# Output projection, its norm, and the queries and scores split into steps in pairs of their own; VectorE's adds placed behind their own pair's steps

### What is the reference?

```python
for layer in range(2):
    h = deltanet_mixer(x, ...) if layer == 0 else dilated_mixer(x, ...)   # both end in ... @ w_out
    x = layer_norm(ALPHA * x + h, ln_mix_g[layer], ln_mix_b[layer])
    f = peer_ffn(x, ...)
    x = layer_norm(ALPHA * x + f, ln_ffn_g[layer], ln_ffn_b[layer])

def peer_ffn(x, w_query, sub_keys, u_tab, v_tab):        # per block of 128 tokens
    qh = (xb @ w_query).reshape(128, 8, 2, 128)
    sc = einsum('thcd,hckd->thck', qh, sub_keys)
    top_s, top_i = lax.top_k(sc, 16)
    cand = top_s[:, :, 0, :, None] + top_s[:, :, 1, None, :]
    best_s, pos = lax.top_k(cand, 16)                    # per token and head
    idx, gate = expert ids at pos, softmax(best_s)
    act = gelu(einsum('thkd,td->thk', u_tab[idx], xb))
    return einsum('thk,thkd->td', gate * act, v_tab[idx])
```

### What was edited?

The queries ("query") and the scores ("sc") of one quarter become two steps with places of their own. Places are pairs here: `SCORES_AT = ((0, 2), (4, 5), (15, 16))` where all stood in pairs 0, 4 and 16. At the end of groups 0 to 2, the output projection ("begun" and "finished"), the broadcast of the norm's rows ("spread"), the norm in three parts, the transposes ("mixed"), the queries and the scores stand in pairs 48 to 56, one step each; before, the whole projection stood in pair 50, the norm and the transposes in pair 53, and queries and scores in pair 56. The mixer's chain ends about one pair (delta rule) or two pairs (attention) earlier. VectorE adds pair i directly behind pair i's steps if they hold work of VectorE, and else behind the dots of pair i + 1, as all were before. The static costs that choose between VectorE and TensorE follow the new steps.

```diff
@@ -66,6 +66,9 @@
 
 
 
+VECTOR_STEPS = ("keys", "scaled", "grams", "started", "masked", "doubled", "values", "carried", "summed", "gated",
+                "normed", "mix_summed", "mix_scaled", "mix_shifted", "measured", "scaled_rows", "shifted", "top", "best", "gates", "experts", "shares", "rotated",
+                "soft", "out")
 SPLIT = ("keys", "grams", "masked", "doubled", "values", "carried", "summed")
 
 
...
@@ -165,8 +168,12 @@
             placed.append((at, st))
 
 
+    def put(pairs, steps):
+        for pair, st in zip(pairs, steps):
+            placed.append((pair / 2, st))
+
     for n in range(1, 4):
-        chain([("scores", g, n)], SCORES_AT[n - 1], SCORES_AT[n - 1])
+        put(SCORES_AT[n - 1], [("query", g, n), ("sc", g, n)])
     for n in range(1, 4):
         chain(choice_steps(g, n), 8 * n - 6.5 + 0.5 * (n == 1), 8 * n - 2.3)
     if g < 3:
...
@@ -178,9 +185,10 @@
             chain([(float(i == 0), st) for steps in places for i, st in enumerate(steps)], *DELTA_AT)
         else:
             chain(attend_steps(g - 1), *ATTEND_AT)
-        chain([(float(kind == "normed"), (kind, min(g, 1), (g + 1) % 2)) for kind in ("begun", "normed", "mixed")],
-              *MIXED_AT)
-        chain([("scores", g + 1, 0)] + choice_steps(g + 1, 0), *NEXT_AT)
+        put(MIXED_AT, [(kind, min(g, 1), (g + 1) % 2) for kind in
+                       ("begun", "finished", "spread", "mix_summed", "mix_scaled", "mix_shifted", "mixed")])
+        put(NEXT_SCORES, [("query", g + 1, 0), ("sc", g + 1, 0)])
+        chain(choice_steps(g + 1, 0), *NEXT_AT)
     out = [[] for _ in range(BATCHES)]
     for at, st in sorted(placed, key=lambda p: p[0]):
         out[int(2 * at)].append(st)
...
@@ -190,12 +198,13 @@
 
 
 
-SCORES_AT = (0.3, 2.0, 8.0)
+SCORES_AT = ((0, 2), (4, 5), (15, 16))
 NORM_AT = (0.4, 0.5, 1.0, 1.5)
-DELTA_AT = (2.6, 24.3)
-ATTEND_AT = (2.6, 25.0)
-MIXED_AT = (25.1, 26.6)
-NEXT_AT = (28.0, 30.4)
+DELTA_AT = (2.6, 23.8)
+ATTEND_AT = (2.6, 24.1)
+MIXED_AT = (48, 49, 50, 51, 52, 53, 54)
+NEXT_SCORES = (55, 56)
+NEXT_AT = (28.6, 30.1)
 
 
 
...
@@ -254,6 +263,12 @@
         return [(("x1T", a, b, n), 2 + n, 1) for n in range(2)]
     if kind == "scores":
         return [(("query", a, b), 4 + b % 2, 1), (("sc", a, b), 2 + b % 2, 1)]
+    if kind == "query":
+        return [((kind, a, b), 4 + b % 2, 1)]
+    if kind == "sc":
+        return [((kind, a, b), 2 + b % 2, 1)]
+    if kind == "spread":
+        return [(("gb", "mix", a, b, i), (2, 3, 6, 7)[i], 1) for i in range(4)]
     if kind == "x2":
         return [(("x2T", a, n), 2 + n, 1) for n in range(2)]
     if kind == "slice":
...
@@ -321,7 +336,9 @@
     "masked": (2.0, 0.0), "after_masked": (0.0, 1.5), "doubled": (2.0, 0.0), "after_doubled": (0.0, 1.5),
     "values": (1.2, 0.0), "after_values": (0.0, 2.7), "carried": (4.0, 0.0), "after_carried": (0.0, 4.4),
     "targets": (1.0, 0.0), "summed": (1.0, 0.0), "after_summed": (0.0, 1.5), "gated": (0.6, 2.5),
-    "begun": (14.0, 0.0), "finished": (7.0, 0.0), "normed": (3.8, 10.0), "mixed": (2.2, 0.0),
+    "begun": (7.0, 0.0), "finished": (7.0, 0.0), "normed": (3.8, 10.0),
+    "spread": (3.8, 0.0), "mix_summed": (0.0, 3.2), "mix_scaled": (0.0, 2.9), "mix_shifted": (0.0, 2.7),
+    "mixed": (2.2, 0.0),
     "x2": (2.2, 0.0), "slice": (7.2, 0.0), "rotated": (0.0, 0.9), "turned": (0.7, 0.0),
     "score": (1.0, 0.0), "soft": (0.0, 1.3), "pturn": (0.8, 0.0), "weigh": (1.1, 0.0), "out": (0.0, 0.6),
     "heads": (0.7, 0.0),
...
@@ -885,11 +904,12 @@
                 for n in range(2):
                     eng.wait_ge(*ps.taken("x1T", layer, t, n))
 
-            def scores(g, n):
-                t = g % 2
+            def query(g, n):
                 w = weights_here("query", g, n)
-                products(("query", g, n), [[(w[:, k, c * P:(c + 1) * P], xTb(k, t)) for k in range(KB)]
+                products(("query", g, n), [[(w[:, k, c * P:(c + 1) * P], xTb(k, g % 2)) for k in range(KB)]
                                            for c in range(4)])
+
+            def sc_products(g, n):
                 eng.wait_ge(sk_land, 16 * (4 * g + n + 1))
                 eng.wait_ge(*ps.taken("query", g, n))
                 products(("sc", g, n), [[(head(qhT, c), head(skb, c))] for c in range(4)])
...
@@ -975,8 +995,6 @@
                     gated(a, b)
                 elif kind == "begun":
                     half_mixed(a, b, 0)
-                    if a + b:
-                        half_mixed(a, b, 1)
                 elif kind == "finished":
                     half_mixed(a, b, 1)
                 elif kind == "normed":
...
@@ -1095,9 +1120,11 @@
                 s, t = n // 2, n % 2
                 copy_out(("z", n), zs[t][:, s * SLICE:(s + 1) * SLICE], func=ACT.Silu)
 
-            def scores(g, n):
+            def query_out(g, n):
+                copy_out(("query", g, n), qhT[:, :])
+
+            def sc_out(g, n):
                 turn = 4 * g + n
-                copy_out(("query", g, n), qhT[:, :])
                 if turn >= 2:
                     eng.wait_ge(idx_ready, 2 * (turn - 1))
                 copy_out(("sc", g, n), sc[:, (n % 2) * SLICE:(n % 2 + 1) * SLICE])
...
@@ -1402,7 +1434,7 @@
                 scaled_rows(t)
                 shifted(which, layer, t)
 
-            def normed(layer, t):
+            def mix_summed(layer, t):
                 for s in range(2):
                     eng.wait_ge(*ps.full("mix", layer, t, s))
                     xs = xtile(t)[:, s * SLICE:(s + 1) * SLICE]
...
@@ -1700,18 +1741,24 @@
                 tt(xtile(g % 2), acc[:, :], banks[:, 0:D], ALU.add).then_inc(sums_taken, 1)
                 eng.wait_ge(sums_taken, g + 1)
 
+            def works(steps):
+                return any(kind.removeprefix("after_") in VECTOR_STEPS and kind not in SPLIT for kind, _, _ in steps)
+
             for g in range(4):
-                for i, steps in enumerate(gather_steps(g)):
+                places = gather_steps(g)
+                for i, steps in enumerate(places):
                     dot_rows(g, i)
-                    if i:
-                        if i == 1 and g:
-                            summed_rows(g - 1)
+                    if i == 1 and g:
+                        summed_rows(g - 1)
+                    if i and not works(places[i - 1]):
                         add_rows(g, i - 1)
-                    elif g:
+                    elif i == 0 and g:
                         add_rows(g - 1, BATCHES - 1)
                         with_residual(g - 1)
                     for st in steps:
                         step(*st)
+                    if works(steps):
+                        add_rows(g, i)
             add_rows(3, BATCHES - 1)
             with_residual(3)
             summed_rows(3)
```

More of the change, by code:

```diff
@@ L385, in step_weights @@
         return [("query", a, b)]
+    if kind == "query":
+        return [(kind, a, b)]
     if kind == "slice":
@@ L690, in step_loads @@
                         small_loads()
-                if st[0] == "scores":
+                if st[0] in ("scores", "query"):
                     load_sub_keys(st[1], st[2])
@@ L988, in step @@
                 elif kind == "scores":
-                    scores(a, b)
+                    query(a, b)
+                    sc_products(a, b)
+                elif kind == "query":
+                    query(a, b)
+                elif kind == "sc":
+                    sc_products(a, b)
+                elif kind == "spread":
+                    norm_broadcast("mix", a, b)
                 elif kind == "x2":
@@ L1171, in step @@
                 elif kind == "scores":
-                    scores(a, b)
+                    query_out(a, b)
+                    sc_out(a, b)
+                elif kind == "query":
+                    query_out(a, b)
+                elif kind == "sc":
+                    sc_out(a, b)
                 elif kind == "gates":
@@ L1412, in normed @@
                     eng.wait_ge(*ps.taken("mix", layer, t, s))
-                layer_norm("mix", layer, t)
+                measured(t)
+            def normed(layer, t):
+                mix_summed(layer, t)
+                scaled_rows(t)
+                shifted("mix", layer, t)
             def top16(rows):
@@ L1570, in step @@
                     normed(a, b)
+                elif kind == "mix_summed":
+                    mix_summed(a, b)
+                elif kind == "mix_shifted":
+                    shifted("mix", a, b)
                 elif kind == "measured":
                     measured(b)
-                elif kind == "scaled_rows":
+                elif kind in ("scaled_rows", "mix_scaled"):
                     scaled_rows(b)
```

### Where does the old version spend its time?

How to read it: one execution, slowest core, us unless ns; L and a number is a source line. 1 busy time by engine, 2 the same in 40 slices (tenths; PEclk the granted TensorE clock), 3 DMA queues, 4 the chain that set the end, 5 groups by cost and what they waited for, 6 DMA issues and landing times. The chain is left out here.

```text
span 1869.4 us, 16257 instructions
## 1 busy us (share of the span) xinstructions
PE 1435.0 (77%) x4934; PEld 799.8 (43%) x4934; DVE 1345.1 (72%) x2938; ACT 526.0 (28%) x1422; POOL 635.3 (34%) x516
## 2 busy tenths in 40 slices
PE   8988846987986897588776798868769778666755
PEld 7766524554533453343333463444335444322211
DVE  3544368788887876686687786677678788888777
ACT  3211013332321321251162222143135233232321
POOL 0000032443443423333243342334234334444552
PEclk9989868998998999799987898979989899888876
DMA  5340299899999999999999999999999999999995
GB/s 203 118 180 1 74 388 369 357 392 412 399 390 422 400 424 424 422 403 426 423 408 418 377 418 423 425 397 399 423 424 412 422 394 422 418 412 419 417 421 246
DMA packets 86950, 688.16 MB, mean 368 GB/s; under 512 B 9664, under 2 KB 9920, under 8 KB 12624
## 3 DMA queue, kind: packets, MB, share of 16 engines
q0 software_dynamic: 73728, 536.90, 70.0%
q1 hardware_dynamic: 13136, 150.21, 19.4%
HBM read 686.03 MB, written 1.05 MB: 368 GB/s over the span
## 5 line engine op out<-in xcount | busy, mean ns | idle before, releaser
L717 POOL DMA_INDIRECT ring<-peer_uv,idx x512 | 635.1, 1240 | 1205.6 <-PE banks L1016 476.8
L1609 DVE CUSTOM_DVE_ANT_0 ring<-ring,x_rows 128x1024 f32<-128x1024 f32 x512 | 615.5, 1224 | 281.3 <-DMA ring<-peer_uv,idx 277.0
L1016 PE MATMUL banks<-ring,diag 128*128 128x512 f32 x1228 | 655.6, 682 | 203.1 <-ACT diag L1210 200.5
L1016 PEld LDWEIGHTS banks<-ring,diag 128*128 128x128 f32 x1228 | 251.8, 217 | 546.0 <-ACT diag L1210 286.8
L740 PE MATMUL banks<-wbuf,xT 128*128 128x512 f32 x640 | 299.7, 626 | 42.5 <-DMA wbuf<-attn_w_q 23.1
L1622 DVE SCALAR_TENSOR_TENSOR acc<-ring,wts,acc 128x1024 f32<-128x1024 f32 x201 | 257.9, 1283 | 7.4 <-ACT wts L1199 1.1
L1194 ACT ACTIVATE gel<-dots 128x2 f32<-128x2 f32 x256 | 51.8, 202 | 653.7 <-DVE dots L1609 653.3
L740 PEld LDWEIGHTS banks<-wbuf,xT 128*128 128x128 f32 x640 | 126.2, 201 | 202.3 <-issue 152.4
L740 PE MATMUL banks<-xT,wbuf 128*128 128x128 f32 (+1 forms) x1344 | 194.2, 306 | 2.9 <-DMA wbuf<-dn_w_in 1.4
L740 PEld LDWEIGHTS banks<-xT,wbuf 128*128 128x128 f32 x1344 | 182.7, 192 | 20.8 <-issue 11.3
L1042 ACT ACTIVATE arena<-banks 128x512 f32<-128x512 f32 (+2 forms) x128 | 75.4, 598 | 304.0 <-PE banks L740 219.8
(11 more groups left out here) (143 smaller groups left out, 933.3 us busy)
## 6 DMA issues: line engine op xcount, KB each, us to landing
wbuf<-shared_w_kv SPq DMA_DIRECT2D x24, 2048.0 KB, 12.1
wbuf<-peer_w_query SPq DMA_DIRECT2D x15, 2048.0 KB, 14.1
wbuf<-attn_w_q SPq DMA_DIRECT2D x12, 2048.0 KB, 11.6
wbuf<-dn_w_in SPq DMA_DIRECT2D x8, 2048.0 KB, 8.4
ring<-peer_uv,idx POOLq DMA_INDIRECT x512, 11.8
wbuf<-attn_w_out SPq DMA_DIRECT2D x4, 2048.0 KB, 11.8
ring<-dn_w_out SPq DMA_DIRECT2D x2, 2048.0 KB, 15.3
sub_keys_t<-peer_sub_keys SPq DMA_DIRECT2D x16, 256.0 KB, 7.9
```

The costliest lines, as they stand in the source:

```text
L717: eng.indirect_dma_start(row(q), None, uv_tab[g // 2], bass.IndirectOffsetOnAxis(ap=idx[:, at:at + 1], axis=0))\
L1016: ins = eng.matmul(banks[:, c * SLICE:(c + 1) * SLICE], lhsT=diag[:, at:at + P], rhs=row(q)[:, D + c * SLICE:D + (c + 1) * SLICE], start=f ...
L1609: eng.tensor_tensor_reduce(up, up, xtile(g % 2), 1.0, 0.0, ALU.mult, ALU.add, dots[:, k:k + 1]).then_inc(dotted, 1)
```

### What were the times without the change?

| what | value |
|---|---|
| median of 3 runs | 1873.11 us |
| profiled execution, its own time | 1871.19 us |
| span of its profile | 1869.4 us |
| PE / DVE / ACT / POOL busy | 77% / 72% / 28% / 34% |
| granted TensorE clock, mean | 0.884 |
| HBM read | 686.03 MB, 368 GB/s over the span |
| share of the gathers' queue, of the 16 DMA engines' span | 70.0% |
| share of the weights' queue | 19.4% |

### Faster or slower?

About level: a run takes 0.47% more time than it did.

The changed kernel takes 1882.93 us (median of 20 runs, 1878.73 to 1887.59) against 1874.03 us before in the same sessions (20 runs, 1863.86 to 1882.55). The ratio is 1.0047, with a 95% interval of 1.0036 to 1.0058: slower by 8.9 us.

The account below looks back on a forecast made before the run. Behind the opening the transfers were taken to bound the kernel. From 1873 us, 6 us were taken off for the group ends and 3 us for VectorE's earlier adds, giving 1864 us, with a range of 1849 to 1877 us.

Parts of the forecast that it names:

- the sum: Whole kernel: 1873 us less 6 us at the group ends and 3 us from VectorE's earlier adds, giving 1864 us.
- What bounds the kernel: Behind the opening, transfers bind at 424 GB/s; no byte moves, so time is won only where DMA engines ran short.
- The group ends win 6 us: Ends of groups 0 to 2: transfers fall short by 9.0 us together; two thirds, 6 us, would be won.
- VectorE's 5.8 us wait for the scores: End of group 1, before VectorE's first top-16: scores came late; the 5.8 us wait was expected to go.
- The longest wait for the next group's indices: End of group 1: GpSimd waited 5.1 us behind the chain of choices; this was expected to shrink.
- The early adds win 3 us: VectorE's adds free buffers a few us sooner; 3 us counted, in holes like the one at 320 us.
- The other side that the forecast named: Added VectorE work delays weights and TensorE's adds, squeezed chains deepen holes; about 1882 us, slower by over 0.5% at 0.13.
- The hole at 320 us: Group 0's delta rule: the deepest hole, 262 GB/s costing 7.6 us; squeezed chains might deepen it.

### Why was the prediction wrong?

The forecast was 1864 us, 9 us faster, with a range of 1849 to 1877 us; the kernel took 1882.93 us, 8.9 us slower than before (ratio 1.0047, 1.0036 to 1.0058). The main cause is a part of the change to which the sum gave no term: to make room for the group ends, that is for the projection, norm, transposes, queries and scores in pairs 48 to 56, the attention's chain of steps was made to end at 24.1 instead of 25.0, and that shifted its first half too. With this constant alone in the kernel before, the time was 1882.67 us against 1873.6 us, a ratio of 1.0054 (1.0035 to 1.0072). With the first half put back and everything else of the change kept, it was 1876.56 us against 1876.35 us, a ratio of 1.0001 (0.9982 to 1.0019).

- **What bounds the kernel: right.** The forecast said that time is only won or lost where the transfers run short of 424 GB/s. Busy times hardly moved (PE 1435.0 to 1435.8 us, VectorE 1345.1 to 1342.8 us), and the shortfall from 424 GB/s, 20 x (424 - r) / 424 us for a 20 us window at r GB/s and summed over all windows behind the opening, rose from 52.4 to 61.9 us, close to the 8.9 us by which the medians differ.
- **The group ends win 6 us: right in size.** With the steps in pairs 48 to 56 and the mixers' tails squeezed to make room, but all else as before, the kernel took 1868.64 us against 1876.35 us, a ratio of 0.9967 (0.9951 to 0.9982), which is 6.2 us. The reason was right in part. VectorE's 5.8 us wait for the scores went, as forecast. The longest wait for the next group's indices, 5.1 us, also went from the changed kernel's group 1 end, but in the kernel of 1868.64 us it stood there at 5.6 us and the time was won all the same; that part of the argument was not what paid.
- **The early adds win 3 us: mis-sized.** VectorE's adds behind their own pair's steps, alone in the kernel before, gave 1873.4 us against 1873.6 us, a ratio of 0.9996 (0.9983 to 1.0009). GpSimd's waits for VectorE's adds did shrink there, from 407.4 to 327.3 us, but its waits for TensorE's adds grew from 476.8 to 543.3 us: most of the waiting was handed from one engine to the other, and the time stayed.
- **The sum, and this is the step that failed.** It read "1873 - 6 - 3" and took the shorter chains of the attention and the delta rule as free. For the attention's they cost about 8.6 us, the distance from the ratio 1.0047 to 1.0001 when its first half was put back. The loss stood mostly in groups 1 and 2, in windows that had been nearly full before: 378 GB/s became 272 at 800 us, and 373 became 277 at 1240 us. A squeeze of 4% (21.5 against 22.4 places) sounds small, but the places are rounded to whole pairs, and the rounding decides which steps meet. In pair 19 the turn of the first head's probabilities on TensorE came to stand in the same pair as the softmax that it needs, and that softmax stands behind a top 16 of 5.3 us (795.05 to 800.39 us) on VectorE. TensorE stood 17.02 us, and two finished rows waited behind it. That these steps meet can be read from the list of steps, without a trace.
- **A second loss, also without a term.** With the attention's front put back, the kernel was still no faster than before, though the group ends alone won 6.2 us. So about 6 us were lost in what remains of the change: the shorter delta rule in group 0, the new pairs of the queries and scores inside the groups, and the early adds.
- **The other side that the forecast named: right in time, partly by luck.** It allowed that the squeeze might deepen the hole at 320 us and its like, with 13% for slower and about 1882 us as its time, from twice 7.6 us lost against 6 us won. The hole at 320 us went only from 262 to 215 GB/s, 2.2 us; by the windows group 0 lost 4.8 us in all and the attention's stretches lost 11.4 us, in places that had shown no deep hole. That 4.8 and 11.4 us come near twice 7.6 us is luck. It also held that VectorE's extra work ahead of the next dots makes TensorE's adds late. This is wrong: the changed kernel with these adds put back still took 1880.3 us, a ratio of 1.0043 (1.0029 to 1.0058).

The 17 us wait is not the whole of the attention's cost. With the turn and the next head's scores moved from pair 19 to pair 20, the changed kernel took 1879.57 us, a ratio of 1.0026 (1.0016 to 1.0035), so about 4 us came back and not all: pair 20 then held four attention steps ahead of its own two rows, and in group 2 the hole appeared one window later, at 269 GB/s. The cause that the runs bear out is the constant, that is the new places of the attention's first half together with what the static costs make of them: 13 rows in each of groups 1 and 2 change hands by the constant alone, and VectorE adds 61 of them instead of 66. Places and owners were not tried apart. Two things speak for the places: the two rows of pair 19 are TensorE's before and after, so the wait there does not come from the owners, and with the first half put back 18 rows in each of the two groups still have another owner than before, at a ratio of 1.0001.

What stays open is where the second loss, about 6 us, comes from. The early adds are worth nothing in the steps of before (0.9996), and in the steps of the change putting them back altered the ratio only from 1.0047 to 1.0043. That leaves the shorter delta rule and the new pairs of the queries and scores, which were not tried apart. The shortfall of the 20 us windows puts most of it in group 0, where both act: 27.5 us with them and 21.9 us without. Open too is what the attention's squeezed tail costs. With the front put back and the tail squeezed, the window at 1420 us stood at 344 GB/s against 408 in the kernel before, and the shortfall in group 2 at 12.5 against 6.9 us.

### What carries over to other kernels?

When a schedule is laid out by fractions that are rounded to slots, a small change of one constant moves many steps at once. Print the list of steps by slot before and after, and look in each slot for a step that waits for a step of the same slot on a busy engine, with a buffer's release queued behind it. In a kernel bound by a ring of transfers, price each stretch by its shortfall from the full rate. Here a wait of 15.28 us of the issuing engine in a full stretch left no hole, and one of 10.68 us, for two rows held behind another step, did. And give every part of a change its own term in the sum, those that only make room for the rest too.

### What did the runs show of the hardware?

- The transfers hid TensorE's 17.02 us wait while it lasted: 417 GB/s from 785 to 802 us, then 328 and 45 GB/s in the next 2 and 6 us. The hole stands behind its cause, where TensorE is busy again, so the window with the low rate is not the one to look for the reason in.
- A wait of GpSimd as long as 15.28 us, for a VectorE add that was ready at 778 us in the changed kernel, left no hole: the 20 us from 780 us on ran at 418 GB/s. With the attention's front put back GpSimd's wait there was even 18.3 us, and that kernel was no slower than before.
- TensorE's granted clock was 1.00 from 775 to 780 us, when it was last busy, and 0.52 from 780 to 785 us, behind 5.85 us without a matmul. It was 0.50, the 1.2 GHz level, through the 17 us in which TensorE stood, and still 0.50 from 802 to 806 us, when it was busy again; only from 808 us on was it back at 1.00, the 2.4 GHz level. The eight matmuls of two rows took 5.37 us from 803.97 us on; eight of the same shape took 3.60 us from 809.84 us on, behind the rise to 1.00. This is 1.8 us more on top of the wait. The Trainium skill, page "TensorE: Matmul & The Clock Gate", section "What's actually happening", says that the clock is halved by default and that activity releases it, and the trace agrees.

```profile
775.00:780.00 5.00, 2.19 (x17) 1.67 (x15) 3.93 (x7) 2.14 (x6) 1.71 (x1) 1.00 1.05 437
780.00:785.00 5.00, 1.61 (x6) 1.35 (x6) 2.84 (x6) 1.16 (x4) 2.19 (x2) 0.52 0.99 416
...
804.00:806.00 2.00, 2.00 (x4) 0.97 (x4) 1.64 (x4) 1.81 (x5) 0.00 (x0) 0.50 0.19 78
806.00:808.00 2.00, 2.00 (x4) 0.73 (x4) 1.45 (x5) 0.31 (x1) 0.13 (x1) 0.62 0.01 4
808.00:810.00 2.00, 2.00 (x11) 1.28 (x10) 0.00 (x0) 1.97 (x4) 1.19 (x2) 1.00 0.33 53
```

- The transfers of a full 20 us window moved some 420 to 430 GB/s, nearly all of it read from HBM. The Trainium skill, page "DMA: Bandwidth & Descriptors", section "Where 436 GB/s comes from", puts the ceiling on the SBUF side at 435.2 GB/s and calls 425 near it; the windows of this kernel agree with that. The same section says that between HBM and SBUF the HBM side, about 358 GB/s, binds. The windows of this kernel, which ran on one core, do not agree: they went up to 430 GB/s.
